# Expert rows of a top-2-of-8 layer: a selection product for all 896 slots, or for 128 with the others sent through DRAM

**Trace summary.** One profiled execution on the slowest core, in us unless ns is written; L12 is line 12 of the kernel. 1 busy time (PEld: TensorE's weight loads), 2 busy tenths in 40 slices (PEclk: granted clock), 3 DMA queues, 4 the chain that ended last, 5 costly groups with the idle time before them and its releaser, 6 DMA issues.

```text
span 1512.1 us, 44722 instructions
## 1 busy us (share of the span) xinstructions
PE 1430.2 (95%) x19890; PEld 1062.4 (70%) x19890; DVE 370.1 (24%) x1021; ACT 159.2 (11%) x378; POOL 137.5 (9%) x230
## 2 busy tenths in 40 slices
PE   4999999999998898999999989989989989999996
PEld 3887888888887787666567757767757755555554
DVE  2816230220203715111111111111111111113334
ACT  2103111101112203100000000000000000000001
POOL 0000043140300000000000000000000000000000
PEclk8999999999999999999999999999999999999999
DMA  9948595646328705759999999999999999999870
GB/s 385 422 165 333 194 372 216 262 188 247 140 84 356 313 0 232 326 193 426 426 421 410 426 426 395 426 426 408 427 425 407 424 427 405 413 426 394 361 308 29
DMA packets 44202, 493.91 MB, mean 327 GB/s; under 512 B 4896, under 2 KB 5152, under 8 KB 5792
## 3 DMA queue, kind: packets, MB, share of 16 engines
q1 hardware_dynamic: 41040, 475.02, 76.4%
q10 hardware_dynamic: 3024, 16.73, 2.7%
HBM read 478.10 MB, written 13.63 MB: 325 GB/s over the span
## 4 chain that ended last, share of the span: by engine, by line
PE 82%; DMA 12%; DVE 4%; ACT 1%; issue 1%; SPq 0%; POOL 0%; DVEq 0%; POOLq 0%
PE PS L744 30%; PE PS L443 20%; PE PS L753 15%; DMA ring<-in_expert_stream 9%; PE PS L598 5%; PE PS L427 2%; DMA arena<-in_expert_stream 2%; DMA ring<-in_dense_stream 2%; PE PS L762 2%; PE PS L724 1%; DVE arena L1052 1%; PE PS L652 1%; PE PS L568 1%; PE PS L580 1%; PE PS L475 1%; PE PS L417 1%
## 5 line engine op out<-in xcount | busy, mean ns | idle before, releaser
L744 PE MATMUL PS<-ring,arena 128*32 128x256 f32 x7040 | 405.4, 381 | 21.7 <-DMA ring<-in_expert_stream 13.1
L744 PEld LDWEIGHTS PS<-ring,arena 128*32 128x32 f32 x7040 | 251.5, 110 | 154.1 <-issue 16.9
L443 PE MATMUL PS<-arena,ring 128*128 128x256 f32 x1408 | 314.2, 384 | 4.3 <-ACT arena L855 2.7
L443 PEld LDWEIGHTS PS<-arena,ring 128*128 128x128 f32 x1408 | 269.9, 193 | 44.5 <-issue 6.3
L753 PE MATMUL PS<-ring,arena 128*32 128x256 f32 x4928 | 298.4, 381 | 0.8 <-DVE consts L1052 0.8
L753 PEld LDWEIGHTS PS<-ring,arena 128*32 128x32 f32 x4928 | 178.6, 111 | 91.4 <-issue 4.4
L744 PE MATMUL PS<-arena 128*32 128x256 f32 x2816 | 162.9, 382 | 10.7 <-DMA arena<-in_expert_stream 7.8
L1052 DVE TENSOR_TENSOR stat<-stat,PS 128x128 f32<-128x128 f32 x154 | 44.4, 288 | 505.3 <-ACT stat L1010 505.3
L1052 DVE TENSOR_TENSOR arena<-arena,PS 128x256 f32 (+1 forms) x123 | 55.3, 449 | 376.3 <-PE PS L443 236.5
L744 PEld LDWEIGHTS PS<-arena 128*32 128x32 f32 x2816 | 101.2, 111 | 63.9 <-DMA arena<-in_expert_stream 9.0
L1602 POOL COPY arena<-arena 128x256 f32 x153 | 61.3, 401 | 817.3 <-PE PS L744 768.8
(11 more groups left out here) (187 smaller groups left out, 603.4 us busy)
## 6 DMA issues: line engine op xcount, KB each, us to landing
ring<-in_expert_stream SPq DMA_DIRECT2D x136, 2048.0 KB, 19.9
ring<-in_dense_stream SPq DMA_DIRECT2D x105, 1024.0 KB, 7.8
arena<-in_expert_stream SPq DMA_DIRECT2D x32, 2048.0 KB, 23.2
ssm_scratch<-arena ACTq DMA_DIRECT2D x12, 1024.0 KB, 5.0
ring<-ssm_scratch SPq DMA_DIRECT2D x12, 1024.0 KB, 9.8
arena<-in_xt ACTq DMA_DIRECT2D x1, 1024.0 KB, 13.9
arena<-in_ssm_small ACTq DMA_DIRECT2D x1, 1024.0 KB, 9.1
out_t<-arena ACTq DMA_DIRECT2D x4, 256.0 KB, 2.6
```

Of the source, the lines that this page charges most:

```text
L443: mm = pe.matmul(PS[:, bank, j * T:(j + 1) * T], w[:, c, j * P:(j + 1) * P], moving[:, c, :], start=(c == 0), stop=(c == NC - 1))
L744: mm = pe.matmul(PS[32 * q:32 * q + 32, 0, 0:256], hbuf[:, c * BLK:(c + 1) * BLK], w[:, q * 256:(q + 1) * 256], start=(c == 0), stop=(c == ...
```

**Starting point.**

| | us |
|---|---|
| median of three runs (lowest to highest) | 1510.95 (1510.21 to 1512.93) |
| span of the profiled execution | 1512.1 |
| TensorE matmul busy | 1430.2 (95%) |
| VectorE busy | 370.1 (24%) |
| ScalarE busy | 159.2 (11%) |
| GpSimd busy | 137.5 (9%) |
| gather products, line 724, 224 matmul records | 26.6 |
| share of the chain that ended last: TensorE, DMA | 82%, 12% |

**Task.**

```python
def _moe_swiglu(h, router_w, router_b, w_gate, w_up, w_down):
    logits = hf @ router_w + router_b                  # (256, 8)
    top_p, top_i = lax.top_k(softmax(logits), 2)       # each token goes to 2 of 8 experts
    top_p = top_p / sum(top_p)
    gates = sum(one_hot(top_i, 8) * top_p[..., None], axis=1)
    for e in range(8):                                 # each expert 1024 -> 3584 -> 1024
        out = out + gates[:, e:e + 1] * _swiglu(hf, w_gate[e], w_up[e], w_down[e])
```

**Modification.** Only the first group of 128 slots is still gathered by a selection product. GpSimd scatters the token-major rows to a scratch tensor in DRAM by four indirect DMAs (two token tiles, first and second choice). ScalarE reads six groups of 128 rows back into `hg`, and TensorE turns each group by eight transposes. The scratch is filled from the input beforehand, since some slots hold no token. The two slots in `more` take loads 7 and 8 in place of 24 and 25. The six groups' comparisons on VectorE and the `places` on GpSimd go, and `spread` moves to `reps`.

```diff
-MORE, MORE_AT = 2, EXPERTS * STEP
+MORE, MORE_AT = 2, RING // 2
...
-        h_tm, sel, places, spread = more[:, 0:2048], more[:, 2048:3840], more[:, 3840:4736], more[:, 4736:5760]
+        h_tm, sel = more[:, 0:2048], more[:, 2048:2304]
...
-        logit_t = reps[:, 256:512]
+        logit_t, spread = reps[:, 256:512], reps
...
                 if prior is None:
-                    sp.wait_ge(e_gather, GATHERS)
-                    sp.wait_ge(spread_psum, 1)
+                    sp.wait_ge(e_gather, 1)
+                    sp.wait_ge(rows_sent, 16 * 4)
...
+            def turn_rows(g):
+
+                pe.wait_ge(rows_back[g - 1], 16)
                 if g >= 2:
                     pe.wait_ge(hg_ready, g - 1)
                 bank = 6 - 2 * (g % 2)
                 for c in range(NC):
-                    for tt in range(2):
-                        mm = pe.matmul(PS[:, bank + c // 4, (c % 4) * SLOT:(c % 4 + 1) * SLOT],
-                                       h_tm[:, tt * D + c * P:tt * D + (c + 1) * P],
-                                       sel[:, tt * MOST * BLK + g * SLOT:tt * MOST * BLK + (g + 1) * SLOT], start=(tt == 0), stop=(tt == 1))
+                    mm = pe.transpose(PS[:, bank + c // 4, (c % 4) * SLOT:(c % 4 + 1) * SLOT],
+                                      hg[:, g * 1024 + c * P:g * 1024 + (c + 1) * P], ident)
                 mm.then_inc(e_gather, 1)
...
-            gather(0)
+            gather_first()
             pe.wait_ge(items_ready, 1)
-            upto = blocks_upto(pe, range(EXPERTS // 2))
-            gather(1)
-            upto += blocks_upto(pe, range(EXPERTS // 2, EXPERTS))
+            upto = blocks_upto(pe)
...
                         for g in GATHER_AT[e]:
-                            gather(g)
+                            turn_rows(g)
...
                         gate_up(at, True)
+                        for g in range(1, GATHERED[0]):
+                            turn_rows(g)
...
+            for n in range(-(-MOST * BLK // T)):
+                rows = min(T, MOST * BLK - n * T)
+                act.dma_start(h_scr[n * T:n * T + rows, :], xt_in.rearrange("p (h d) -> (p h) d", d=D)[0:rows, :]).then_inc(rows_filled, 16)
+
             for f in range(FF_UNITS):
...
             take_gathered(0)
-            take_gathered(1)
+            act.wait_ge(rows_sent, 16 * 4)
+            for g in range(1, GATHERS):
+                act.dma_start(hg[:, g * 1024:(g + 1) * 1024], h_scr[g * SLOT:(g + 1) * SLOT, :]).then_inc(rows_back[g - 1], 16)
...
+            for k in range(2):
+                s = dve.tensor_copy(slots_i[:, 2 * k:2 * k + 2], slot_of[k])
+            s.then_inc(slots_ready, 1)
...
+            pool.wait_ge(rows_filled, 16 * -(-MOST * BLK // T))
+            pool.wait_ge(htm_ready, 4)
+            pool.wait_ge(slots_ready, 1)
+            for t_ in range(2):
+                for k in range(2):
+                    pool.indirect_dma_start(out=h_scr[:, :], out_offset=bass.IndirectOffsetOnAxis(ap=slots_i[:, 2 * k + t_:2 * k + t_ + 1], axis=0),
+                                            in_=h_tm[:, t_ * D:(t_ + 1) * D], in_offset=None).then_inc(rows_sent, 16)
```

More of the change, by code:

```diff
@@ L159, with trunk_kernel @@
 assert len(ORDER) == DENSE
-def trunk_kernel(nc, xt_in, pos_in, cols_in, consts_in, ssm_in, dense_in, expert_in, ssm_scr, out):
+def trunk_kernel(nc, xt_in, pos_in, cols_in, consts_in, ssm_in, dense_in, expert_in, ssm_scr, h_scr, out):
     ctx = ExitStack()
@@ L188, in trunk_kernel @@
         items = sb("items", EXPERTS, I32)
+        slots_i = sb("slots_i", 4, I32)
         m8 = sb("m8", TILES)
@@ L307, in trunk_kernel @@
         (logits_turned, logits_taken, logits_ready, htm_psum, htm_ready, picked_ready, gap_ready,) = [sem(n) for n in "logits_turned logits_taken logits_ready htm_psum htm_ready picked_ready gap_ready".split()]
-        (pick_exp, pos_ready, items_ready, places_ready, sel_ready,) = [sem(n) for n in "pick_exp pos_ready items_ready places_ready sel_ready".split()]
+        (pick_exp, pos_ready, items_ready, sel_ready,) = [sem(n) for n in "pick_exp pos_ready items_ready sel_ready".split()]
         (e_gather, hg_ready, spread_ready, spread_psum, reps_ready, more_full0, more_full1) = [sem(n) for n in "e_gather hg_ready spread_ready spread_psum reps_ready more_full0 more_full1".split()]
@@ L313, in trunk_kernel @@
         (out_stored,) = [sem(n) for n in "out_stored".split()]
+        rows_filled, slots_ready = sem("rows_filled"), sem("slots_ready")
+        rows_sent, rows_back = sem("rows_sent"), [sem(f"rows_back{g}") for g in range(1, GATHERS)]
         def slot(n):
@@ L713, in _, with gather_first @@
             pe.matmul(PS[:, 2, 16:24], ones, M[:, 8:16], start=False, stop=True).then_inc(pos_ready, 1)
-            def gather(g):
-                pe.wait_ge(sel_ready, g + 1)
+            def gather_first():
+                pe.wait_ge(sel_ready, 1)
+                for c in range(NC):
+                    for tt in range(2):
+                        mm = pe.matmul(PS[:, 6 + c // 4, (c % 4) * SLOT:(c % 4 + 1) * SLOT],
+                                       h_tm[:, tt * D + c * P:tt * D + (c + 1) * P], sel[:, tt * SLOT:(tt + 1) * SLOT],
+                                       start=(tt == 0), stop=(tt == 1))
+                mm.then_inc(e_gather, 1)
+            def turn_rows(g):
+                pe.wait_ge(rows_back[g - 1], 16)
                 if g >= 2:
@@ L1024, in _ @@
                     silu().then_inc(silu_ready, 1)
+                    for g in range(1, GATHERED[0]):
+                        take_gathered(g)
                 with act.Fori(upto[e - 1] if e else 1, upto[e]) as j:
@@ L1436, in _ @@
             link(dve.tensor_reduce(slot_of[1], v2(rest), AX.X, ALU.add))
[L1438 to L1450, removed]
+            for k in range(2):
+                s = dve.tensor_copy(slots_i[:, 2 * k:2 * k + 2], slot_of[k])
+            s.then_inc(slots_ready, 1)
+            for t_ in range(2):
+                s = dve.tensor_scalar(sel[:, t_ * SLOT:(t_ + 1) * SLOT], iota, slot_of[0][:, t_:t_ + 1], None, ALU.is_equal)
+            link(s)
+            for t_ in range(2):
+                part_of = sel[:, t_ * SLOT:(t_ + 1) * SLOT]
+                s = dve.scalar_tensor_tensor(part_of, iota, slot_of[1][:, t_:t_ + 1], part_of, ALU.is_equal, ALU.add)
+            s.then_inc(sel_ready, 1)
             dve.wait_ge(pick_exp, 1)
@@ L1718 @@
     out = nc.dram_tensor("out_t", (P, NC * T), F32, kind="ExternalOutput").ap()
-    trunk_kernel(nc, *args, ssm_scr, out)
+    h_scr = nc.dram_tensor("row_scratch", (MOST * BLK, D), F32, kind="Internal").ap()
+    trunk_kernel(nc, *args, ssm_scr, h_scr, out)
     res = run_bass_kernel_spmd(nc, [arrays], core_ids=[0]).results[0]["out_t"]
```

**Forecast.** The prediction took the expert weight stream on the DMA engines as the bound from 663 to 1400 us. Expert 1 15 us late, less 10 for two early loads, minus about 1 for cheaper turns: 1515 us, 8 in 10 between 1501 and 1528.

**Outcome.** Run time went up by 0.92%.

The changed kernel takes 1524.74 us (median of 4 runs, 1522.54 to 1525.5) against 1510.78 us before in the same comparison; the ratio is 1.0092 with a 95% interval of 1.0077 to 1.0106. That is 14.0 us slower. The spans of the two profiled executions are 1523.2 and 1512.1 us, 11.1 us apart.

A forecast was written before the change was run, and what follows sets the result against it.

The forecast's parts named there:

- The expert stream bounds the stretch from 663 to 1400 us, and only its start moves the end: From 663 to 1400 us: DMA engines 99% busy at 414 GB/s; only the expert stream's earlier or later start moves the end.
- If engines alternate by packet, the scatter, asked for near 597, lands near 622: Rows' way out to DRAM: behind seven queued loads, packets of 11.6 KB against 4 KB, the scatter lands about 622 us.
- The even share by bytes: Strongest opposing case: scatter gets an even share, rows back at 618, expert 1 at 629, 6 us gained, 1505 us.
- The first group, read beside two new loads, is back 8 us later: Rows' way back from DRAM: scatter landed about 622 us, first group read beside two new loads back about 630.
- Expert 1 starts near 641, 15 us late: Start of expert 1: near 641 us instead of 625.5, 15 us late, its weights coming free as much later.
- The two early loads give the stream 10 us: Around 643 us, where the stream idles: two loads put ahead give it 10 us, if slots 3 and 4 free near 656.
- The sum: Whole kernel: 15 us late, less 10 for two early loads, minus about 1 for cheaper later turns.
- 1 us for cheaper later turns: TensorE's later turns, by transposes instead of gathers: about 1 us off the total.
- the filling of the scratch hides: Dense stage: filling the DRAM scratch there should hide; no size given.

**Why the prediction was right in its direction and too small in its size.**

The main cause of the slower time is that the scatter of the rows was queued beside seven 2 MB loads of expert weights. It landed 24.7 us after its last issue, where it needs 4.9 us with four of the seven held back. With those four held back until the rows had returned, the whole kernel took 1503.3 us instead of 1524.7, less than the 1511.5 of the kernel before beside it; with them held only until the scatter had landed it took 1504.8.

The forecast was 4 us slower and 14.0 were measured. The time lies inside the stated range of 1501 to 1528, but slower had been given a chance of only 0.52.

- *The expert stream bounds the stretch from 663 to 1400 us, and only its start moves the end.* Borne out: DMA engines are 98% busy there after as well. With the four loads held, moving two later loads of the stream ahead made the kernel 9.3 us shorter (1512.7 to 1503.3) with the same work on TensorE. Without those two, the rows' path took what the selection products took, 1512.7 us, ratio 0.9999 (0.9980 to 1.0017), although TensorE has some 12 us less to do.
- *If engines alternate by packet, the scatter, asked for near 597, lands near 622.* The turns by packet are borne out: from 604 to 612 us both queues moved 181 packets, the stream with 2.70 MB and the scatter with 0.61. The even share by bytes, which was the way to 1505 us, did not occur. The landing is not as near as it looks. It came at 623.4 in a trace whose stream began 2.7 us earlier than the one read for the forecast: 43.3 us after the stream's first load, where 622 stands for 39.2, so 4.1 us too late. Nor does 622 follow from the forecast's own packets of 11.6 and 4 KB, which give the scatter a quarter of 414 GB/s, 20 us for 2.1 MB and a landing about 617. Beside it the packets had 14.9 and 3.4 KB, and its share was 18%. That 622 was nearly met is partly luck.
- *The first group, read beside two new loads, is back 8 us later.* It took 8.4 us. With those two loads held until the third group was back the first read took 3.4 us, and the kernel 1519.8 us.
- *Expert 1 starts near 641, 15 us late.* This is the step that was too small: it started at 647.3, 21.8 us late, and 24.5 us late counted from the stream's first load in each trace. Of the 9 us missing, 4.1 are the later landing and 0.4 the read. The granted clock, which the forecast put at nothing, accounts for 3.5: TensorE idled 23.6 us, its clock was granted at 0.50 from 630 to 635 us, which is 1.2 of its 2.4 GHz, and the first turn took 1.98 us instead of 1.04 and the next block's gate and up 6.18 instead of 3.66. Another 0.8 are the two turns for expert 1, from whose start to the first block 3.75 us passed where about 3 had been allowed. The Trainium skill, page "TensorE: Matmul & The Clock Gate", section "Part 1: The HAM clock gate", has these two levels and says that activity releases the lower one. The trace agrees, since with unused products in the wait the mean clock from 605 to 635 us was 0.97 instead of 0.61. That kernel took 1524.4 us, though, which can't be told from 1524.7, so the clock is no main cause.
- *The two early loads give the stream 10 us.* Right where the rows come in time: with the loads beside the scatter held, the early loads made 1503.3 out of 1512.7 us, 9.3 us. With the scatter slow, the kernel without them took 1527.2 us, 2.5 us more, with intervals that overlap. They also slowed the read, so that expert 1 came 5.5 us later with them, counted from the stream's first load; the forecast had counted that delay in the late rows, so the term itself stands.
- *The sum.* 15 late less 10 less 1 was 4 us slower. With the measured lateness it is 24.5 less 10 less 1, 13.5 us, against 14.0 in the medians. The profiled spans differ by 11.1 only because the trace after had reached the stream's first load 2.7 us sooner. The 1 us for cheaper later turns was never tried by itself. That the filling of the scratch hides was not tried either, but no trace of a changed kernel reached the stream's first load later than the trace before.

**What to carry to other kernels.**

Before a small transfer that the next step waits for is issued behind a deep prefetch, count what is queued on the same engines: here it took 24.7 us in place of 4.9, as packets of 3.4 KB against packets of 14.9 KB got about a fifth of the engines' time. Holding back the prefetch that wasn't needed yet, for as long as the small transfer ran, turned 14 us lost into 8 us won with one wait, without moving a byte less. Where buffers come free in order of use, a late consumer shows up as idle DMA engines later: the rows were back at 631.8 us, and the engines idled from 660 to 675. So both ends have to be looked at before extra buffers are credited.

It also pays to ask whether the wait is needed where it stands. TensorE waited 23.6 us for group 1 ahead of expert 0's second block, while on this input that block and expert 1's first two needed only group 0, which was already in place. Turning group 1 later was not tried.

When two traces are compared, times are best counted from an event that lies ahead of the change and is common to both; here that moved expert 1's delay from 21.8 to 24.5 us.

**What the runs showed of the hardware that had not been expected.**

The DMA engines gave two queues the same number of packets, though those of one were over four times as large: 181 against 181 in 8 us, at 2.70 against 0.61 MB. An indirect DMA of 128 rows of 4 KB held GpSimd for 0.95 to 1.20 us, and four of them, 2.1 MB, landed 4.8 to 4.9 us after the last was issued when four of the seven loads were held.

The stretch ahead of the changed part is not the same length in every execution. The expert stream's first load was issued at 582.8 us before and at 578.4 to 581.9 in the traces of the seven changed kernels, which have the same code up to there, so single traces of these kernels compare to a few us only.
